# Spreading the softmax shares in six of eight head groups: on-chip transposes, or eight columns through DRAM

### What does this kernel compute?

```python
p = jnp.exp(s - m)
denom = jnp.sum(p, axis=-1)
num = jnp.einsum('bhrnqk,bhrnkd->bhrnqd', p.astype(v.dtype), vw, ...)
o = num / denom[..., None]
...
p = jax.nn.softmax(scores, axis=-1)     # the other eight heads
...
o_a = merge(dilated_mixture_attention(qa, ka, heads(va, N_HEADS_A))) * jax.nn.silu(ga)
o_b = merge(moba_attention(qb, kb, heads(vb, N_HEADS_B))) * jax.nn.silu(gb)
```

### What does the change do?

In six of the eight groups (all but `g` = 1, `q` = 1 of each layer) VectorE writes 1/sum as eight adjacent columns; TensorE turns them with one transpose into eight rows; ScalarE copies the 8x128 rows out of PSUM; GpSimd issues a transfer of them to DRAM and, when it has landed, two that read them back to `y`, each row repeated over 64 partitions. VectorE's multiplication then waits for the second of these. The sums are taken at units 18, 22, 27 of layer 1 (before 20, 24, 29) and 13, 17, 25 of layer 2 (before 15, 18, 27), the multiplications stand at units 22, 26, 31 and 17, 21, 29. The other two groups keep the old way.

```diff
-                B1[l].setdefault(((20, 24), (15, 18))[l][q], []).insert(0, ("r", (0, q)))
-                B1[l].setdefault(((29, 32), (27, 30))[l][q], []).insert(0, ("r", (1, q)))
+                B1[l].setdefault(((18, 22), (13, 17))[l][q], []).insert(0, ("r", (0, q)))
+                B1[l].setdefault(((27, 32), (25, 30))[l][q], []).insert(0, ("r", (1, q)))
         for l in range(2):
+            for g, q, u in ((0, 0, (22, 17)[l]), (0, 1, (26, 21)[l]), (1, 0, (31, 29)[l])):
+                B1[l].setdefault(u, []).append(("w", (g, q)))
...
+                    elif what == "r" and i != (1, 1):
+                        pe_shares(e, l, *i)
...
-            if v in (3, 5):
-                pe_spread(e, l, g, v // 4)
+            if v == 5 and g:
+                pe_spread(e, l, 1, 1)
...
+        def pe_shares(e, l, g, q):
+
+            b = BANK["R", l, g, q] = HB3.take()
+            for f in b.free():
+                e.wait_ge(*f)
+            e.wait_ge(*done(DE, "recip", l, g, q))
+            e.tr(b.ap[0:8, 0:128], share_cols[:, l, g, q, :], ident).then_inc(TRP.sem, TRP.put("R", l, g, q))
+            b.till = ((AE, "share", l, g, q),)
...
+        def act_shares(e, l, g, q):
+
+            e.wait_ge(*done(TRP, "R", l, g, q))
+            if l:
+                e.wait_ge(*done(TRP, "R", 0, 1, 1))
+            e.act(share_rows(g, q), BANK["R", l, g, q].ap[0:8, 0:128], ACT.Copy).then_inc(AE.sem, AE.put("share", l, g, q))
...
+        def pool_shares(e, l, g, q):
+
+            n = l * 3 + g * 2 + q
+            e.wait_ge(*done(AE, "share", l, g, q))
+            e.dma(shares[n].rearrange("h (j t) -> (h j) t", j=2), share_rows(g, q)).then_inc(
+                LD["share_out"].sem, LD["share_out"].put(l, g, q, by=16))
+            for f in rows_turned(f"a{l}") + (squares_done("cx0") if l else []):
+                e.wait_ge(*f)
+            e.wait_ge(*done(LD["share_out"], l, g, q))
+            if n:
+                e.wait_ge(*done(LD["share_in"], *((n - 1) // 3, (n - 1) % 3 // 2, (n - 1) % 3 % 2)))
+            for x in range(2):
+                o = y[64 * x:64 * x + 64, q, g * 512:(g + 1) * 512].rearrange("p (a b) -> p a b", a=2)
+                e.dma(o, shares[n].rearrange("(a x) t -> x a t", x=2)[x].partition_broadcast(64)).then_inc(
+                    LD["share_in"].sem, LD["share_in"].put(*((l, g, q) if x else (l, g, q, 0)), by=16))
...
-            e.recip(r, r).then_inc(DE.sem, DE.put("recip", l, g, q))
+            o = r if g and q else share_cols[:, l, g, q, :].rearrange("p (h j) -> p h j", j=2)
+            e.recip(o, r).then_inc(DE.sem, DE.put("recip", l, g, q))
...
         def dve_weighed(e, l, g, q):
...
-            e.wait_ge(*done(AE, "R", l, g, q))
+            e.wait_ge(*(done(AE, "R", l, 1, 1) if g and q else done(LD["share_in"], l, g, q)))
             e.wait_ge(*done(PVS, l, g, q * 4 + 3))
             e.tt(c, bank[7].ap[:, :], c, ALU.mult).then_inc(DE.sem, DE.put("O", l, g, q))
...
         def pool_block1(e, l):
+            if l == 0:
+                pool_shares(e, 0, 0, 0)
+                pool_shares(e, 0, 0, 1)
             pool_gate(e, f"a{l}")
             if l == 1:
+                pool_shares(e, 1, 0, 0)
                 pool_rstd(e, "cx0")
+                pool_shares(e, 1, 0, 1)
+            pool_shares(e, l, 1, 0)
+            if l == 1:
                 pool_norm(e, "cx0")
```

More of the change, by code:

```diff
@@ L426, in build @@
         stat = sb("stat", [128, 2, 2, 8, 4])
+        share_cols = sb("share_cols", [128, 2, 2, 2, 8])
         st_, hs, nst, hr = sb("mlst", [128, 4, 24]), sb("mlhs", [128, 8]), sb("nast", [128, 8, 8]), sb("mlhr", [128, 8])
@@ L464, in build @@
         PO = signal("pool_out")
-        LD = {k: signal("load_" + k) for k in ("cb", "cb2", "cst", "cst2", "vec", "x", "pos", "xc", "blk", "small", "mlm", "nb0", "nb1", "nb2", "nb3",
+        LD = {k: signal("load_" + k) for k in ("cb", "cb2", "cst", "cst2", "vec", "x", "pos", "xc", "blk", "small", "share_out", "share_in", "mlm", "nb0", "nb1", "nb2", "nb3",
                                                 "sg", "fg", "out", "row", "g0", "g1", "g2")}
@@ L1169, in act_attention @@
                     act_weights(e, l, g, 2 * v - 2 + x)
-                if v in (3, 5) and not x:
-                    act_spread(e, l, g, v // 4)
+                if v == 5 and g and not x:
+                    act_spread(e, l, 1, 1)
                 if v < 4:
@@ L1177, in act_repeat @@
             e.wait_ge(*done(DE, "recip", l, g, q))
-            if q or g:
-                e.wait_ge(*done(TRP, "R", l, g if q else 0, 1 - q))
+            e.wait_ge(*done(LD["share_out"], l, 1, 0))
             r = stat[:, l, g, 4 * q:4 * q + 4, 2:4].rearrange("p h j -> p j h")
@@ L1190, in act_spread, with share_rows @@
                 AE.sem, AE.put("R", l, g, q))
+        def share_rows(g, q):
+            return SG[3][0:8, (2 * g + q) * 128:(2 * g + q) * 128 + 128]
+        def act_shares(e, l, g, q):
[3 more added lines that the diff above has]
+            e.act(share_rows(g, q), BANK["R", l, g, q].ap[0:8, 0:128], ACT.Copy).then_inc(AE.sem, AE.put("share", l, g, q))
+        shares = nc.dram_tensor("shares", (6, 4, 256), F32).ap()
+        def pool_shares(e, l, g, q):
[12 more added lines that the diff above has]
+                    LD["share_in"].sem, LD["share_in"].put(*((l, g, q) if x else (l, g, q, 0)), by=16))
         def act_weights(e, l, g, h):
@@ L1211, in dve_attention @@
                 dve_scores(e, l, g, 2 * v + 1)
-            if v in (3, 5):
-                dve_weighed(e, l, g, v // 4)
+            if v == 5 and g:
+                dve_weighed(e, l, 1, 1)
         def dve_scores(e, l, g, h):
@@ L1324, in act_block1 @@
                     if what == "r":
-                        act_repeat(e, l, *i)
+                        if i == (1, 1):
+                            act_repeat(e, l, *i)
+                        else:
+                            act_shares(e, l, *i)
                     elif what in "AB":
@@ L1425, in dve_block1 @@
                         dve_attention(e, l, "AB".index(what), i)
+                    elif what == "w":
+                        dve_weighed(e, l, *i)
                     elif what == "gated":
```

### What does the profiler show before the change?

How to read it: one execution, slowest core, us unless ns; L and a number is a source line. 1 busy time by engine, 2 the same in 40 slices (tenths; PEclk the granted TensorE clock), 3 DMA queues, 4 the chain that set the end, 5 groups by cost and what they waited for, 6 DMA issues and landing times. The chain is left out here.

```text
span 1566.4 us, 20595 instructions
## 1 busy us (share of the span) xinstructions
PE 1547.9 (99%) x7890; PEld 1288.4 (82%) x7890; DVE 1174.3 (75%) x1919; ACT 770.4 (49%) x1230; POOL 87.1 (6%) x129
## 2 busy tenths in 40 slices
PE   7999999999999999999999999999999999999998
PEld 5888778888888888887777888888888888888887
DVE  8889899859986665477766898878887667666654
ACT  5767766532212222264556565445555563455542
POOL 2000000300000000030010100010000100010000
PEclk9999999999999999999999999999999999999999
DMA  9987667337666664252133787857787585565550
GB/s 378 372 308 268 244 255 251 108 121 268 215 219 239 225 217 175 94 177 81 62 95 105 287 313 294 326 205 287 264 285 279 210 310 194 173 218 189 192 193 28
DMA packets 94627, 341.71 MB, mean 218 GB/s; under 512 B 11057, under 2 KB 11697, under 8 KB 94274
## 3 DMA queue, kind: packets, MB, share of 16 engines
q1 hardware_dynamic: 90706, 327.58, 58.0%
q0 software_dynamic: 3824, 12.82, 2.4%
HBM read 339.27 MB, written 1.09 MB: 217 GB/s over the span
## 5 line engine op out<-in xcount | busy, mean ns | idle before, releaser
L298 ACT ACTIVATE sb_hi<-sb_w 128x1024 fp32r<-128x1024 f32 x428 | 431.3, 1051 | 284.7 <-DMA sb_w<-in_w 241.7
L292 PE MATMUL bank<-sb_hT,sb_hi 128*128 128x512 f32 (+1 forms) x1856 | 474.6, 376 | 0.0
L292 PEld LDWEIGHTS bank<-sb_hT,sb_hi 128*128 128x128 f32 x1856 | 336.0, 189 | 59.3 <-DVE sb_gTm020l L301 0.2
L292 PE MATMUL bank<-sb_hi,sb_hT 128*128 128x512 f32 x1152 | 370.2, 395 | 3.1 <-ACT sb_hT L298 1.3
L292 PEld LDWEIGHTS bank<-sb_hi,sb_hT 128*128 128x128 f32 x1152 | 215.7, 188 | 53.4 <-issue 4.7
L312 DVE CUSTOM_DVE_ANT_0 sb_w<-sb_w,sb_cb 128x1024 f32<-128x1024 f32 x144 | 174.9, 1219 | 0.0
L301 DVE TENSOR_TENSOR sb_sg<-bank,sb_sg 128x512 f32<-128x512 f32 (+1 forms) x90 | 58.7, 660 | 97.4 <-ACT sb_sg L298 76.5
L298 ACT ACTIVATE sb_sg<-bank 128x512 f32<-128x512 f32 (+2 forms) x100 | 56.0, 573 | 111.7 <-PE bank L292 111.3
L298 ACT ACTIVATE sb_arena<-bank 128x512 f32<-128x512 f32 (+1 forms) x106 | 56.3, 558 | 53.9 <-PE bank L292 32.9
L301 DVE TENSOR_TENSOR sb_tm<-bank,sb_rows 128x512 f32<-128x512 f32 (+1 forms) x41 | 28.1, 684 | 66.1 <-PE bank L292 63.3
L298 ACT ACTIVATE sb_XN<-sb_X 128x512 f32<-128x512 f32 x33 | 20.7, 629 | 105.9 <-DVE sb_X L301 99.8
(11 more groups left out here) (488 smaller groups left out, 3028.8 us busy)
## 6 DMA issues: line engine op xcount, KB each, us to landing
sb_w<-in_w SPq DMA_DIRECT2D x428, 512.0 KB, 4.4
sb_w<-in_mw SPq DMA_DIRECT2D x192, 512.0 KB, 4.9
sb_rows<-gate_rows POOLq DMA_DIRECT2D x9, 512.0 KB, 6.1
sb_rows<-in_na_rpb POOLq DMA_DIRECT2D x16, 96.0 KB, 4.0
sb_X<-in_x SPq DMA_DIRECT2D x1, 1024.0 KB, 4.9
sb_cb<-in_cvec POOLq DMA_DIRECT2D x2, 512.0 KB, 8.7
sb_XC<-in_ctx POOLq DMA_DIRECT2D x1, 1024.0 KB, 12.9
sb_arena<-in_sg_ln_g POOLq DMA_DIRECT2D x1, 1024.0 KB, 6.0
```

The costliest lines, as they stand in the source:

```text
L292: return self.e.matmul(out, a, b, start=start, stop=stop)
L298: return self.e.activation(out, a, f, **kw)
```

### What were the times without the change?

| | before |
|---|---|
| median of 3 runs | 1568.73 us (1568.43 to 1569.56) |
| the profiled execution, its own time | 1568.39 us |
| its span in the profile | 1566.4 us |
| TensorE matmul busy | 1547.9 us (99%) |
| VectorE busy | 1174.3 us (75%) |
| ScalarE busy | 770.4 us (49%) |
| GpSimd busy | 87.1 us (6%) |
| granted TensorE clock, mean | 0.999 |

### What happened to the run time?

New time over old: 1.0065, so slower.

| | before | after |
|---|---|---|
| median | 1568.7 us (1568.43 to 1569.56) | 1578.79 us (1578.68 to 1579.57) |
| ratio, with its 95% interval | | 1.0065 (1.0053 to 1.0078) |
| span of the profiled execution | 1566.4 us | 1576.9 us |
| TensorE matmul busy | 1547.9 us, 7890 matmuls | 1549.0 us, 7872 matmuls |
| ScalarE busy | 770.4 us | 767.0 us |

What follows compares the result with a forecast made beforehand. TensorE was taken to bound the kernel in both layers, with VectorE close behind in layer 2. From 1568.7 us, 2.7 us less for transposes and about 2.2 us more for waits gave 1568.2 us, range 1565.0 to 1573.0.

Steps and rivals of the forecast that it cites:

- Eighteen fewer transposes save 2.7 us: TensorE, six groups: three of four transposes go, about 0.15 us each, at most 0.17% of 1568.7 us.
- ScalarE's shorter work counts for nothing: Two wide ScalarE operations per group go; counted as no gain, since TensorE doesn't wait for ScalarE.
- The earlier sums make TensorE wait some 2 us over six groups: Sums one unit after their last head's scores: TensorE waits 0.3 to 0.5 us for the columns per group.
- The trip takes some 13 us and mostly fits into four units: Shares through DRAM and back: some 13 us against about 15 us for four units, without much to spare.
- The strongest way to the slower side: DRAM trip some 5 us longer under load, bank 7 held, TensorE loses 1 to 2 us per group; slower: chance 0.27.
- the rival: Slow DRAM trip makes VectorE hold bank 7 in six groups: near 1576 us; chance of slower by over 0.2%: 0.27.

### Why it came out so

The main cause is where the steps were put, not the trip through DRAM: TensorE, which sets the end, now waits for VectorE, in two kinds of places of about equal weight. One is the third multiplication of each layer, which frees bank 7 (where TensorE writes the next weighted values) and was moved one unit (one weight tile's turn) later: 3.9 us of waits, and 1.5 us at half clock behind the longer one. The other is the columns, for which TensorE waits in the unit in which VectorE makes them: 4.6 us, the six transpositions themselves included, and 1.1 us that follow from VectorE's delay in layer 2. With the eighteen transfers left out and all else kept, the kernel still took 1577.3 us against 1578.8 us. With the third multiplication put back one unit it took 1573.9 us. With that, the sums one unit later, the transposition of the columns one unit behind the reciprocal, and no transfers it took 1567.6 us, against 1573.0 us for the same kernel with the transposition in the reciprocal's unit.

- *Eighteen fewer transposes save 2.7 us.* Right: the 24 that are gone took 2.8 us out of TensorE's stream, and in the run where none is waited for, the six single ones put back 0.02 to 0.11 us each.
- *ScalarE's shorter work counts for nothing.* Right as far as the runs show: its busy time fell by 3.4 us, and TensorE's waits for it in the places of the change didn't fall; the one before a transposition of softmax weights grew from 0.7 to 1.9 us.
- *The earlier sums make TensorE wait some 2 us over six groups.* The kind of wait was right, the size was off: 4.6 us in these places, and 1.1 us more in layer 2, where VectorE is busy for 19.1 of 20 us and passes its delay on. The reason given, that the last exponentials end too late, is only a part. With the sums one unit later the exponentials were long done, and the waits were 4.1 us, since VectorE had the unit's weight work ahead of the reciprocal. Before the change TensorE's transposes followed the reciprocal by 1.8 us or more in these six groups, further down its program.
- *The trip takes some 13 us and mostly fits into four units.* Right: 11 to 13 us in five groups and 14.5 us in the sixth, and no multiplication waited for it.
- *The strongest way to the slower side: a slow trip holds bank 7, and the kernel ends near 1576 us.* The wait for bank 7 came, in two groups, but not by the trip: it was the same without transfers. The prediction had no term for the third multiplication's move to the end of the next unit, behind 1.2 us of low part, and in layer 2 behind 2.6 us of gating and `y` as well. It cost 3.9 us of waits and 1.5 us at 1.2 GHz behind the longer one, and this is the step that failed most. That the rival's time was nearer to the measured one than the forecast is luck.
- *Nothing was counted at the end of the program.* GpSimd's closing drain grew from 4.35 to 5.82 us with eighteen more transfers, and nothing ran beside its last 1.5 us, which the kernel's time shows in full: it fell from 1578.8 to 1577.3 us without them.

So the forecast of 1568.2 us had the gain and missed some 9 us of costs that lie in the order of the programs, and 1.5 us at the end. Another 0.75 us was lost in the stages behind the layers, and its cause stays open.

The trip isn't innocent altogether. With all of the change, the third multiplication back and the transposition one unit behind the reciprocal it took 1576.0 us. Its transfers began later, VectorE waited 2.7 us for one landing, and TensorE lost 2.1 us by that. The rest wasn't the trip's directly: with the sums as early as the trip wants them VectorE also waited 1.75 us for an exponential in layer 2, TensorE lost 2.0 us more to VectorE there, and 1.5 us at half clock followed. With the sums one unit later and the transposition in the same unit, the smallest margin between a landing and its multiplication was 1.3 us. The fastest arrangement was run without transfers alone, so whether any places would free both ends at once stays open.

### What carries over to other kernels?

When a step moves in one engine's program, read where each of the engines stands at that moment: where one runs a unit behind, a hand-over inside the same unit becomes a wait for the engine that sets the end, as in five of the six places here. Price the new place of the consumer as well as the new source; what stands ahead of it in its own queue counts as much as the landing. And set the gain, less than 2.8 us of transposes here, beside the number of new hand-overs, six, before building a longer way around.

### What was not expected of the hardware?

The drain with which GpSimd ends the program took 4.35 us in each kernel with 45 transfers issued by GpSimd, and 5.82 us in each with 63: 1.47 us for eighteen, some 0.08 us each in the mean, although the last had landed 1300 us earlier. Whether the number of transfers or their size sets it was not separated. In the kernel before, the drain already ended the program, 0.1 us behind SyncE's last instruction before the common end, so what was added to it lengthened the program.

In the changed kernel the clock fell to 1.2 GHz behind the wait of 2.48 us, and not behind waits of 1.32 us in layer 1 and 1.86 us in layer 2. With the third multiplication back it fell behind the wait of 1.84 us, at the place where 1.86 us had left it at 2.4 GHz. So the length of the single wait doesn't decide it in these traces. Each such stretch cost TensorE some 1.5 us.
